# Suffix sums of stick-breaking attention: key-block log terms added on VectorE, two segments in one product

**Profiler page.** How to read it: one execution, slowest core, us unless ns; L and a number is a source line. 1 busy time by engine, 2 the same in 40 slices (tenths; PEclk the granted TensorE clock), 3 DMA queues, 4 the chain that set the end, 5 groups by cost and what they waited for, 6 DMA issues and landing times.

```text
span 1733.2 us, 20083 instructions
## 1 busy us (share of the span) xinstructions
PE 1694.6 (98%) x8152; PEld 1175.2 (68%) x8152; DVE 696.9 (40%) x1126; ACT 605.5 (35%) x786; POOL 579.9 (33%) x280
## 2 busy tenths in 40 slices
PE   8999999999999999999999999999999999999998
PEld 5777766344434444436788877777788888888885
DVE  6766535233333333348651023333344421212145
ACT  5664444111000100114761255554333432323233
POOL 2331234222012202014334435554444343434342
PEclk9999999999999999999999999999999999999998
DMA  5221165899999999983122111112242222222301
GB/s 214 74 73 50 53 267 192 345 419 421 421 421 421 421 421 421 421 332 122 61 86 97 49 49 49 49 49 97 82 163 97 97 98 98 97 98 98 121 25 49
DMA packets 79068, 312.74 MB, mean 180 GB/s; under 512 B 3168, under 2 KB 6656, under 8 KB 54272
## 3 DMA queue, kind: packets, MB, share of 16 engines
q1 hardware_dynamic: 78416, 309.85, 45.8%
q0 software_dynamic: 272, 1.05, 0.2%
q10 hardware_dynamic: 288, 0.52, 0.1%
HBM read 307.22 MB, written 4.19 MB: 180 GB/s over the span
## 4 chain that ended last, share of the span: by engine, by line
PE 90%; DVE 6%; ACT 2%; issue 1%; POOL 1%; DMA 0%; POOLq 0%; SPq 0%; DVEq 0%; ACTq 0%
PE ps L925 44%; PE ps L1307 13%; PE ps L977 8%; PE ps L1331 7%; PE ps L1260 4%; PE ps L923 3%; PE ps L1457 2%; PE ps L1276 2%; PE ps L1277 1%; PE ps L1442 1%; PE ps L1500 1%; PE ps L1424 1%; DVE sb_xT L2398 1%; DVE sb_h_low L2117 1%; DVE sb_hT L2375 0%
## 5 line engine op out<-in xcount | busy, mean ns | idle before, releaser
L848 POOL TENSOR_TENSOR sb_w_parts<-sb_slot,sb_w_parts 128x2048 fp32r<-128x2048 f32 x59 | 274.9, 4661 | 379.0 <-ACT sb_w_parts L1550 379.0
L925 PE MATMUL ps<-sb_h_high,sb_w_parts 128*128 128x512 f32 x1120 | 268.3, 392 | 0.0
L925 PEld LDWEIGHTS ps<-sb_h_high,sb_w_parts 128*128 128x128 f32 x1120 | 210.1, 188 | 47.0 <-issue 3.1
L1550 ACT ACTIVATE sb_w_parts<-sb_slot 128x2048 fp32r<-128x2048 f32 x59 | 112.8, 1913 | 195.6 <-PE ps L925 186.7
L1307 PE MATMUL ps<-sb_slot,sb_hT 128*64 128x512 f32 x768 | 171.1, 594 | 0.0
L925 PE MATMUL ps<-sb_hidden_high,sb_w_parts 128*128 128x512 f32 x704 | 165.0, 389 | 0.0
L925 PEld LDWEIGHTS ps<-sb_hidden_high,sb_w_parts 128*128 128x128 f32 x704 | 132.1, 188 | 27.5
L812 POOL TENSOR_TENSOR sb_tile_parts<-sb_slot,sb_tile_parts 128x1024 fp32r<-128x1024 f32 x32 | 77.8, 2431 | 184.6 <-ACT sb_tile_parts L1550 184.6
L925 PE MATMUL ps<-sb_h_low,sb_w_parts 128*128 128x512 f32 x560 | 138.0, 389 | 0.0
L1307 PEld LDWEIGHTS ps<-sb_slot,sb_hT 128*64 128x64 f32 x768 | 53.5, 137 | 106.2 <-issue 106.2
L834 POOL TENSOR_SCALAR sb_chosen<-sb_cst,sb_small 128x256 fp32r<-128x256 f32 x28 | 25.4, 924 | 293.4 <-PE ps L1260 293.4
(11 more groups left out here) (344 smaller groups left out, 2688.9 us busy)
## 6 DMA issues: line engine op xcount, KB each, us to landing
sb_slot<-w_up SPq DMA_DIRECT2D x24, 2048.0 KB, 15.1
sb_slot<-w_gate SPq DMA_DIRECT2D x24, 2048.0 KB, 15.0
sb_slot<-w_down SPq DMA_DIRECT2D x21, 2048.0 KB, 15.2
sb_slot<-w_in SPq DMA_DIRECT2D x14, 2048.0 KB, 7.9
sb_R<-w_down SPq DMA_DIRECT2D x11, 2048.0 KB, 15.4
sb_slot<-tiles SPq DMA_DIRECT2D x32, 512.0 KB, 3.4
sb_R<-w_gate SPq DMA_DIRECT2D x8, 2048.0 KB, 14.5
sb_R<-w_up SPq DMA_DIRECT2D x8, 2048.0 KB, 15.5
```

Source lines behind the costliest of these rows:

```text
L848: nc.gpsimd.tensor_tensor(low, raw_part(g), high.bitcast(F32), ALU.subtract).then_inc(w_low, 1)
L925: ins = nc.tensor.matmul(o, w[:, k, at:at + P], h[:, k, :], start=first, stop=last)
L1550: return nc.scalar.activation(dst, src, f, **kw)
```

**Starting point.**

| | before |
|---|---|
| time, median of 3 (lowest to highest) | 1735.37 us (1735.35 to 1736.21) |
| profiled execution's span | 1733.2 us |
| TensorE busy | 1694.6 us, 98% |
| VectorE busy | 696.9 us, 40% |
| ScalarE busy | 605.5 us, 35% |
| GpSimd busy | 579.9 us, 33% |
| suffix-sum products (line 1457), share of the chain that ended last | 2% |
| first and last start of these products | 1023.5 and 1178.9 us |

**Computes.**

```python
z = jnp.einsum('bhqd,bhkd->bhqk', q_blk, k).astype(jnp.float32) * scale
causal = key_pos[None, :] < q_pos[:, None]
log_1m = jnp.where(causal, jax.nn.log_sigmoid(-z), 0.0)
suffix = lax.cumsum(log_1m, axis=3, reverse=True) - log_1m
att = jnp.where(causal, jnp.exp(jax.nn.log_sigmoid(z) + suffix), 0.0)
return jnp.einsum('bhqk,bhkd->bhqd', att.astype(v.dtype), v)
```

**Modification.** The two segments of the second bank go into one product of 512 columns with the triangle. The products of the last key block in full fp32 are gone; its terms go as fp32r in high and low parts like the others. The ones-product of key block 1 onto segment 0 is cut from 384 to 128 columns. VectorE adds the terms of key blocks 1 to 3 for the last two query blocks (`Lsum`), rounds the sum to fp32r, and GpSimd (VectorE for head 1) subtracts to get its low part; the signal `tail_done` comes after the new cast. `Lsum` and its low part lie in constants' space no longer read and in a new tile.

```diff
+        below = CONST["reset"][0]
+        Lsum = [view(cst, below + 256 * i, 256) for i in range(2)]
+        Lsum_low = [view(sum_parts, below + 256 * i, 256) for i in range(2)]
+        Lsum_high = [view(sum_parts, below + 512, 256), WP[:, 2 * PAN - 256:2 * PAN]]
...
                             pool.wait_ge(tail_done, h + 1)
-                            for c, w_ in ((0, 896), (1024, 256)):
-                                ins = nc.gpsimd.tensor_tensor(Llow[h % 2][:, c:c + w_], Lb[h % 2][:, c:c + w_],
-                                                              Lhigh[h % 2][:, c:c + w_].bitcast(F32), ALU.subtract)
-                            ins = nc.gpsimd.tensor_tensor(Ltail_low[h % 2], Ltail[h % 2], Ltail_high[h % 2].bitcast(F32), ALU.subtract)
+                            for low, L, high in ((Llow, Lb, Lhigh), (Lsum_low, Lsum, Lsum_high), (Ltail_low, Ltail, Ltail_high)):
+                                ins = nc.gpsimd.tensor_tensor(low[h % 2], L[h % 2], high[h % 2].bitcast(F32), ALU.subtract)
                             ins.then_inc(sp_low, 1)
...
                     def suffix(h, L):
 
-                        for jt in range(3):
-                            c, w_ = SEG[jt]
-                            ins = summed_keys(h, jt, 0, w_, tri_r, L[h % 2][:, c:c + w_])
-                        c, w_ = SEG[1]
-                        return summed_keys(h, 0, P, w_, ones_r, L[h % 2][:, c:c + w_])
+                        for at, w_ in ((0, 512), (512, 512), (1024, 256)):
+                            onto(h, at, w_, tri_r, L[h % 2][:, at:at + w_])
+                        onto(h, P, P, ones_r, L[h % 2][:, SEG[1][0]:SEG[1][0] + P])
+                        onto(h, SEG[2][0] + P, P, ones_r, L[h % 2][:, SEG[3][0]:SEG[3][0] + P])
+
+                    def suffix_sums(h, tail, total):
+
+                        onto(h, SEG[1][0] + P, 2 * P, ones_r, tail[h % 2])
+                        return onto(h, 2 * P, 2 * P, ones_r, total[h % 2])
 
                     def suffix_high(h):
                         pe.wait_ge(sp_done, h + 1)
                         suffix(h, Lhigh)
-                        c, w_ = SEG[3]
-                        last = Lb[h % 2][:, c:c + w_]
-                        summed_keys(h, 3, 0, P, C("negtri"), last)
-                        summed_keys(h, 2, P, P, C("negones"), last)
                         pe.wait_ge(tail_done, h + 1)
-                        for jt in range(2):
-                            summed_keys(h, jt, (2 - jt) * P, 2 * P, ones_r, Ltail_high[h % 2])
+                        suffix_sums(h, Ltail_high, Lsum_high)
...
                         suffix(h, Llow)
-                        for jt in range(2):
-                            ins = summed_keys(h, jt, (2 - jt) * P, 2 * P, ones_r, Ltail_low[h % 2])
-                        ins.then_inc(tri_done, 1)
+                        suffix_sums(h, Ltail_low, Lsum_low).then_inc(tri_done, 1)
...
                         link(v.tensor_tensor(Ltail[h % 2][:, P:2 * P], Lb[h % 2][:, c2 + P:c2 + 2 * P], Lb[h % 2][:, c3:c3 + P], ALU.add))
-                        v.tensor_copy(Ltail_high[h % 2], Ltail[h % 2]).then_inc(tail_done, 1)
+                        (c1, _) = SEG[1]
+                        link(v.tensor_tensor(Lsum[h % 2], Lb[h % 2][:, c1 + P:c1 + 3 * P], Ltail[h % 2], ALU.add))
+                        v.tensor_copy(Ltail_high[h % 2], Ltail[h % 2])
+                        v.tensor_copy(Lsum_high[h % 2], Lsum[h % 2]).then_inc(tail_done, 1)
...
-                            for c, w_ in ((0, 896), (1024, 256)):
-                                v.tensor_tensor(Llow[1][:, c:c + w_], Lb[1][:, c:c + w_], Lhigh[1][:, c:c + w_].bitcast(F32), ALU.subtract)
+                            v.tensor_tensor(Llow[1], Lb[1], Lhigh[1].bitcast(F32), ALU.subtract)
+                            v.tensor_tensor(Lsum_low[1], Lsum[1], Lsum_high[1].bitcast(F32), ALU.subtract)
```

More of the change, by code:

```diff
@@ L339, in build @@
         F_parts = sb("F_parts", 1024, F32R)
-        cst = sb("cst", NCONST)
+        with ExitStack() as consts:
+            cst = consts.enter_context(nc.sbuf_tensor("sb_cst", [P, NCONST], F32))
+        sum_parts = sb("sum_parts", NCONST, F32R)
         prm = sb("prm", NGAIN)
@@ L1452, in _, with onto @@
                         continue
-                    def summed_keys(h, jt, at, w_, stationary, L):
-                        o = SEG[jt][0] + at
-                        return nc.tensor.matmul(ps_[:, 3 * (h % 2) + o // 512, o % 512:o % 512 + w_], stationary, L,
+                    def onto(h, at, w_, stationary, L):
+                        return nc.tensor.matmul(ps_[:, 3 * (h % 2) + at // 512, at % 512:at % 512 + w_], stationary, L,
                                                 start=False, stop=False, skip_group_check=True)
                     def suffix(h, L):
-                        for jt in range(3):
-                            c, w_ = SEG[jt]
-                            ins = summed_keys(h, jt, 0, w_, tri_r, L[h % 2][:, c:c + w_])
-                        c, w_ = SEG[1]
-                        return summed_keys(h, 0, P, w_, ones_r, L[h % 2][:, c:c + w_])
+                        for at, w_ in ((0, 512), (512, 512), (1024, 256)):
[5 more added lines that the diff above has]
+                        return onto(h, 2 * P, 2 * P, ones_r, total[h % 2])
                     def suffix_high(h):
```

**Estimate beforehand.** TensorE was taken to bound the stick-attention stage, with no slack on the VectorE, GpSimd, low-half path. Seven pairs at 1.55 us (10.8 us) plus 1.1 us for the first made 11.9 us, 1747.3; predicted 1747 us, range 1742 to 1751.

**Effect.** New time over old: 1.0182, so slower.

| | before | after |
|---|---|---|
| time, median (lowest to highest), 5 runs each | 1736.21 us (1735.35 to 1737.74) | 1768.88 us (1765.98 to 1770.33) |
| profiled execution's span | 1733.2 us | 1765.4 us |
| TensorE busy | 1694.6 us | 1704.0 us |
| VectorE busy | 696.9 us | 716.1 us |
| GpSimd busy | 579.9 us | 595.2 us |

The ratio is 1.0182, 95% interval 1.0171 to 1.0193: the kernel became 32.7 us slower. The forecast was 11.9 us. In the kernel before, the 0.8 us were one wait, in the first pair.

What follows compares the result with a forecast made beforehand.

Steps and rivals of the forecast that it cites:

- TensorE's products get about 0.3 us a head cheaper: Stick-attention stage, TensorE: last segment's full fp32 products go, short products come; 5 us over 16 heads, vanishing in the wait.
- the path VectorE tail, GpSimd, odd head's low half has no slack: Ahead of the odd head's low products: GpSimd's low parts already arrive together with TensorE or just after it.
- the added work delays the odd head's low products by 1.55 us a pair: Odd head: VectorE's addition and cast 0.6 us, GpSimd's subtractions 0.95 more; 10.8 us over seven pairs.
- the short product that the prediction had only set against the savings: One more short product in each half of a head's suffix sums on TensorE, estimated at about 0.1 us each or less.
- the even head hides its delay: Even head of a pair: the fill's sixteen products stand in between, so its later low parts cost nothing.
- TensorE's wait costs only its own length: Ahead of the odd head's low products: TensorE waits over 2 us; each of seven pairs was counted as ending 1.55 us later.
- The first pair, estimated at 1.1 us: First head pair, where VectorE makes the odd head's low parts: 1.1 us added to the sum.

**Why the prediction was wrong.**

The main cause of the slowdown: the work moved to VectorE and GpSimd makes low parts come late, and TensorE waits for them once in each head pair, for 3.06 us in the seven later pairs (the odd head's low parts) and 2.58 us in the first (the even head's). The wait is 24.0 us in all in the trace after, against 0.8 us before. About 10.7 us more are lost because TensorE's clock falls behind most of these waits: 8.8 us in the later pairs, 1.9 us in the first. With the changed products kept and GpSimd's long subtraction left out for heads 2 to 15, the kernel took 1735.5 us, 0.9992 of the kernel before, so the products by themselves aren't the cause; with the products of before and only VectorE's and GpSimd's additions it took 1758.3 us, 1.0121 of it. The rest up to 1.0182 comes mostly by the clock: with the new products the wait of a later pair was 3.06 us and the clock fell in six of seven, with those of before 2.28 us and one of seven. That the wait's length made this difference isn't shown.

Point by point:

- **That TensorE's products get about 0.3 us a head cheaper, and that this is worth nothing**: right. A high half took 1.03 us instead of 1.37, and without the later pairs' wait a pair took 20.75 us instead of 21.37. In the changed kernel nothing of this arrives, since the next group starts when GpSimd is done; it only makes the wait longer.
- **That the path VectorE tail, GpSimd, odd head's low half has no slack**: right. VectorE's addition and cast alone, on the kernel before, made it 1.0054 times as long (1745.9 us), and each later pair 1.17 us longer.
- **That the added work delays the odd head's low products by 1.55 us a pair (0.6 us on VectorE, 0.95 us on GpSimd)**: right as the cost of the work, in part by luck, and too little as the delay. With GpSimd idle while VectorE made the odd head's parts, and TensorE kept busy in most of the wait, a pair took 22.97 us, 1.6 us more than before. But GpSimd's part was 0.75 us and not 0.95 (from its start to TensorE's it is 4.32 us for 3.57), and 0.11 us came from TensorE's low half, which stands behind the wait and became longer (1.15 us for 1.04) by the short product that the prediction had only set against the savings; VectorE's part was 0.65 us for the 0.6 forecast (its chain took 3.66 us for 3.01 once GpSimd was out of its way). In the changed kernel a pair whose clock stayed up took 24.10 us, 2.7 us more. **This is the first step that failed**: durations were taken from rows in which the two engines hardly overlapped. The trace of before had the collision in its first pair (a 128-element copy of 0.74 us beside a GpSimd subtraction of 1.30). The prediction said that the even head hides its delay. For TensorE it does in the later pairs; but the delayed GpSimd work of the even head then lies over VectorE's small operations of the odd head, on the critical path. There the 128-element copy took 0.76 us for 0.22, the 128-element addition 0.84 for 0.28, and GpSimd's 256-element subtraction 1.32 for 0.74. Leaving out GpSimd's long subtraction for even heads brought the copy and the addition back to 0.22 and 0.28 us and a pair to 22.92 us where the clock held: 1.18 us a pair, 8.3 us in seven.
- **That TensorE's wait costs only its own length**: **the second step that failed**, a term that the sum didn't have. In six of the seven later pairs, and in the first, the granted clock fell behind the wait (1.00 in the wait, 0.64 in the 4.8 us after it in one pair) and a pair took 25.3 to 25.9 us instead of 24.1. Filling the wait with products that nothing reads, the rest unchanged, made the kernel faster, from 1.0182 to 1.0119 times the kernel before, and all later pairs 24.15 to 24.17 us long at the full clock.
- **The first pair, estimated at 1.1 us for the odd head's low parts on VectorE**: too small, and by another path. It cost 2.75 us (from score group to score group 22.65 us for 19.90). TensorE waits there for the even head's low parts on GpSimd, as no projection products stand between that head's two halves; the low products started 1.46 us later after the score group. Its 21 suffix products behind the wait took 4.99 us at the lowered clock; at the full clock 21 such products of a later pair took 3.12 us in the run without GpSimd's long subtraction. That is 1.9 us for the clock and 0.9 us for the rest (the 1.46 us less what the products save), near the estimate by luck.

The sum, worked out from the pairs in the traces: 7 x 1.55 us added work (22.92 less 21.37), 7 x 1.18 us overlap of the two engines, 8.8 us clock in the later pairs (the excess of each over 24.10 us: 1.56, 0, 1.22, 1.79, 1.23, 1.78 and 1.26), and 2.75 us in the first pair. Together 10.9 + 8.3 + 8.8 + 2.75 = 30.7 us (30.70 before rounding) of the 32.2 us by which the profiled spans differ; 0.9 us of the rest had come up ahead of the stage, where the change does nothing.

On the overlap the Trainium skill, page "SBUF — State Buffer", section "Who interferes with whom", says that VectorE and GpSimd share one pair of ports, that a copy in a two-port mode or a VectorE instruction with two inputs in SBUF contends with GpSimd's reads, and that whoever came first holds the pair and the other is blocked. The trace agrees for the copy (0.76 us for 0.22) and the two-input addition (0.84 for 0.28); each ended just behind one of GpSimd's subtractions (1075.46 behind 1075.38, 1076.22 behind 1076.08). By that rule the overlap should have been a term of the sum.

On the clock the Trainium skill, page "TensorE: Matmul & The Clock Gate", section "What's actually happening", says that the granted clock depends on how busy the array has been of late. The run with the filled wait agrees, by the granted clock of 1.00 in all its later pairs.

What stays open: why the clock held in one pair of the changed kernel, with the same wait of 3.06 us, is not shown by any of these runs, nor why it fell in one pair of seven behind waits of 2.28 us and in five of seven behind waits of 1.87. GpSimd's added work was run only on top of VectorE's, not by itself. Nor was it tried to start GpSimd's long subtraction on the earlier signal of VectorE, ahead of the tail.

**What to carry to other kernels.**

Before work is moved from a bounding engine to helpers, look for the place where the helpers arrive together with it: there each added microsecond of the helpers counts in full, and what the bounding engine saves ahead of that place counts nothing. Costs of small VectorE operations are to be taken with GpSimd at work beside them if the change makes the two overlap, since a delay that is hidden for one head can lengthen the chain of the next. Read the odd pairs of the trace too, the first above all: here it showed the collision before anything was changed. And where TensorE will wait some microseconds again and again, add the clock to the sum: here it was a third of the loss, and products that nobody reads, put into the wait, were faster than waiting.

**What the runs showed of the hardware.**

- The clock's fall didn't go by the length of the wait alone. In the seven later pairs it fell behind six of seven waits of 3.06 us, behind five of seven of 1.87 us (full change without GpSimd's long subtraction for even heads), behind one of seven of 2.28 us (products of before with the vector side), and behind none of 1.06 us (VectorE's addition and cast alone). In a pair where it fell, the pair took 1.2 to 1.8 us longer.
- Two fp32r products of 128 columns took 0.18 us of TensorE's time in the changed kernel (1072.09 to the next group's start at 1072.27), so about 0.1 us each. The five products they end, of 512, 512, 256, 128 and 128 columns, took 0.74 us (1071.53 to 1072.27); the four of before, of 512, 384, 256 and 384 columns, 0.69 us. A full fp32 product of 128 columns took 0.18 us, as two instructions (two products from 1070.35 to 1070.71).
- GpSimd's subtraction grew by 2.2 and 2.1 ns for each further element (739 ns for 256, 2137 for 896, 2939 for 1280 elements), but beside VectorE's 1280-element cast one of 256 took 1321 ns in the mean.
